# The samples' products in four column groups of TensorE instead of two

## The diff under test

Sample k blocks go to four groups of 32 PE columns (k mod 4) in the projections and in the output projection, and the samples' values go to four groups by sample. The layouts around them follow: `diag`, `pspread` and the columns of `catT` are indexed by four groups, `pick` sums four 0/1 blocks, and the copies out of PSUM take all 128 partitions in one instruction; the fill of `partial` goes.

```diff
--- before.py
+++ after.py
@@ -907,8 +907,7 @@
                     if PICKED[c]:
                         act.wait_ge(part_picked, PICKED[c])
                     act.wait_ge(pick_ready, 1)
-                    nc.scalar.activation(partial[0:32], ps[0:32, piece % 2, :], ACT.Copy)
-                    nc.scalar.activation(partial[64:96], ps[64:96, piece % 2, :], ACT.Copy).then_inc(piece_out, 1)
+                    nc.scalar.activation(partial, ps[:, piece % 2, :], ACT.Copy).then_inc(piece_out, 1)
                 else:
                     nc.scalar.activation(dst[:, m, :], ps[:, piece % 2, :], ACT.Silu if (c, m) == (GB, NT - 1) else fn).then_inc(piece_out, 1)
 
@@ -1129,8 +1128,7 @@
                         if u == late:
                             act.wait_ge(wo_done, 2 * u + 2)
                             act.wait_ge(late_clear, 1)
-                            nc.scalar.activation(partial_late[0:32], ps[0:32, 4:6, :], ACT.Copy)
-                            nc.scalar.activation(partial_late[64:96], ps[64:96, 4:6, :], ACT.Copy).then_inc(act_step, 1)
+                            nc.scalar.activation(partial_late, ps[:, 4:6, :], ACT.Copy).then_inc(act_step, 1)
                         if u < TILES:
                             t = TILE_ORDER[0][u]
                             act.wait_ge(x_added, u + 1)
@@ -1255,8 +1253,7 @@
             dve.wait_ge(rel_ready, 1)
             V.tensor_copy(relrep[0:BUCKETS + 1], wide(relx[0:BUCKETS + 1, :], [BUCKETS + 1, NB, HEADS], 1)).then_inc(rel_ready, 1)
             dve.wait_ge(consts_in, 32)
-            V.memset(partial, 0.0)
-            V.tensor_tensor(pick, ident[:, 32 - NB:32], ident[:, 96 - NB:96], ALU.add).then_inc(pick_ready, 1)
+            V.tensor_reduce(pick, ident.rearrange("p (g c) -> p c g", g=4)[:, 32 - NB:32, :], AX.X, ALU.add).then_inc(pick_ready, 1)
             dve.wait_ge(brow_done, 1)
             V.tensor_copy(brow[0:HEADS], ps[0:HEADS, 4:6, :].rearrange("p a b -> p (a b)")[:, 0:ROWW]).then_inc(brow_ready, 1)
             V.tensor_copy(dbias[0:32], ps[0:32, 6, 0:NDEC]).then_inc(brow_ready, 1)
@@ -1463,13 +1460,13 @@
                     dve.wait_ge(act_step, DECODE_EXPED)
                     link(V.reciprocal(dstat[0:32, 2:3], dstat[0:32, 1:2]))
                     link(V.tensor_scalar(dlog[0:32], dlog[0:32], dstat[0:32, 2:3], None, ALU.mult))
-                    V.tensor_scalar(diag[0:32].rearrange("p (g q h) -> p q g h", g=2, q=4), ident[0:32, 0:32].rearrange("p (q g h) -> p q g h", q=4, g=2),
+                    V.tensor_scalar(diag[0:32].rearrange("p (g q h) -> p q g h", g=4, q=2), ident[0:32, 0:32].rearrange("p (q g h) -> p q g h", q=2, g=4),
                                     dlog[0:32, NDEC - 1:NDEC], None, ALU.mult).then_inc(decode_step, 1)
                 if s == DECODE0 + 3:
                     dve.wait_ge(sample_step, PROBS_TURNED)
                     for t in range(2):
-                        V.tensor_copy(at(13888 + 256 * t, 4 * 68).rearrange("p (q r) -> p q r", q=4)[:, :, 0:64].rearrange("p q (g c) -> p q g c", g=2)[:, :, :, 0:4],
-                                      ps[:, 7, 288 + 32 * t:288 + 32 * t + 32].rearrange("p (q g h) -> p q g h", q=4, g=2)).then_inc(decode_step, 1)
+                        V.tensor_copy(at(13888 + 256 * t, 2 * 132).rearrange("p (q r) -> p q r", q=2)[:, :, 0:128].rearrange("p q (g c) -> p q g c", g=4)[:, :, :, 0:4],
+                                      ps[:, 7, 288 + 32 * t:288 + 32 * t + 32].rearrange("p (q g h) -> p q g h", q=2, g=4)).then_inc(decode_step, 1)
 
             for u in range(UNIT[QB, 0], UNITS + 1):
                 s = 2 * u
@@ -1519,15 +1516,13 @@
 
             def sample_attended():
                 dve.wait_ge(sample_step, ATTENDED)
-                for g in range(2):
-                    r_ = slice(64 * g, 64 * g + 32)
-                    V.tensor_copy(dheads[r_], ps[r_, 1, :]).then_inc(decode_step, 1)
+                V.tensor_copy(dheads, ps[:, 1, :]).then_inc(decode_step, 2)
 
             def sample_columns():
                 dve.wait_ge(sample_step, HEADS_TURNED)
                 for h in range(HEADS):
-                    last = V.tensor_copy(catT[:, h, SEQ:TOK].rearrange("p (q g) -> p q g", q=4),
-                                         ps[:, 3, h * P:(h + 1) * P].rearrange("p (g r) -> p r g", g=2)[:, h:h + 16:4, :])
+                    last = V.tensor_copy(catT[:, h, SEQ:TOK].rearrange("p (q g) -> p q g", q=2),
+                                         ps[:, 3, h * P:(h + 1) * P].rearrange("p (g r) -> p r g", g=4)[:, h:h + 8:4, :])
                 last.then_inc(cat_ready, 1)
 
             def combine(l, t):
@@ -1869,9 +1864,9 @@
                         last = T.matmul(ps[:, piece % 2, 0:HALF], w1v[:, slot, k, m * P:(m + 1) * P], hT[:, k, part * HALF:(part + 1) * HALF],
                                         start=(k == 0), stop=(k == KC - 1))
                     elif m == NT:
-                        r_ = slice(64 * (k % 2), 64 * (k % 2) + 32)
+                        r_ = slice(32 * (k % 4), 32 * (k % 4) + 32)
                         last = T.matmul(ps[r_, piece % 2, :], hT[:, k, TOK - 32:TOK], w1v[:, slot, k, :],
-                                        start=(k < 2), stop=(k >= KC - 2))
+                                        start=(k < 4), stop=(k >= KC - 4), tile_position=(0, 32 * (k % 4)))
                     else:
                         last = T.matmul(ps[:, piece % 2, :], hT[:, k, m * P:(m + 1) * P], w1v[:, slot, k, :],
                                         start=(k == 0), stop=(k == KC - 1))
@@ -2029,16 +2024,16 @@
                 for i in range(2):
                     pe.wait_ge(ring_in[VALUE_SLOTS[i]], CACHE_IN)
                 pe.wait_ge(vrow_in, 16)
-                for q in range(4):
+                for q in range(2):
                     for t in range(2):
-                        for g in range(2):
-                            b = 2 * q + g
-                            T.matmul(ps[64 * g:64 * g + 32, 1, :], pspread[:, t, 32 * b:32 * b + 32], kvv[:, VALUE_SLOTS[b // 4], b % 4, t, :],
-                                     start=(q == 0 and t == 0), stop=False, skip_group_check=True)
+                        for g in range(4):
+                            b = 4 * q + g
+                            T.matmul(ps[32 * g:32 * g + 32, 1, :], pspread[:, t, 32 * b:32 * b + 32], kvv[:, VALUE_SLOTS[b // 4], b % 4, t, :],
+                                     start=(q == 0 and t == 0), stop=False, skip_group_check=True, tile_position=(0, 32 * g))
                 for h in range(HEADS):
-                    for g in range(2):
-                        last = T.matmul(ps[64 * g:64 * g + 16, 1, h * DH:(h + 1) * DH], diag[0:32, 16 * g:16 * g + 16], vrow[0:32],
-                                        start=False, stop=True, skip_group_check=True)
+                    for g in range(4):
+                        last = T.matmul(ps[32 * g:32 * g + 8, 1, h * DH:(h + 1) * DH], diag[0:32, 8 * g:8 * g + 8], vrow[0:32],
+                                        start=False, stop=True, skip_group_check=True, tile_position=(0, 32 * g))
                 last.then_inc(sample_step, 1)
 
             def sample_heads_turned():
```

## The program it belongs to

```python
h = rmsnorm(x, norm_mix[layer])
proj = jnp.dot(h, w_in[e])                       # 1024 -> 7 parts of 512
qa, ka, va, qb, fb, ib, gb = jnp.split(proj, PROJ_SPLITS, axis=-1)
oa = dilated_attention(qa, ka, va, win_k_prev[e], win_v_prev[e], pos0, rel_bias)   # samples: over a cache
ob, s_fin = hgrn2(qb, fb, ib, gb, hgrn_prev[e], lb_all[e], hgrn_gnorm[e])
mix = jnp.dot(jnp.concatenate([oa, ob], -1), w_out[e])
x = x + mix
...
h = rmsnorm(x, norm_ffn[layer])
x = x + hier_moe(h, ...)     # top-1 of 4 groups, top-2 of 8 experts; 32 experts a layer
```

## The kernel as it stood

| | |
|---|---|
| median of 3 runs | 1499.63 us (1499.25 to 1505.31) |
| profiled execution: its time, its span | 1500.89 us, 1499.1 us |
| TensorE busy | 1278.8 us, 85% |
| VectorE, ScalarE, GpSimd busy | 363.6, 250.4, 83.0 us |
| HBM read, written | 479.75 MB, 36.56 MB |
| chain that ended last: TensorE, DMA, VectorE, ScalarE | 52%, 40%, 3%, 2% |
| matmul instructions of the samples at the changed lines | L1873 x48, L2036 x32, L2040 x16, L2133 x32 |

### Its profile

The page is one execution under the profiler, slowest core; times in us unless marked ns, Lnnn a source line. Parts: engine busy times, 40 slices in busy tenths (PEclk is TensorE's granted clock), DMA queues, the critical chain, the costliest instruction groups (busy, mean ns, idle before and its releaser), DMA issues.

```text
span 1499.1 us, 14478 instructions
## 1 busy us (share of the span) xinstructions
PE 1278.8 (85%) x5836; PEld 619.9 (41%) x5836; DVE 363.6 (24%) x831; ACT 250.4 (17%) x444; POOL 83.0 (6%) x100
## 2 busy tenths in 40 slices
PE   6998989999999976878788888998978887877875
PEld 3687865644453322322223233853323322232221
DVE  2055467531251000110001004651001000010006
ACT  3243443332210000000000001520000000000002
POOL 1000000000000010000000000000000000000000
PEclk9999999999999998999999999989999998999998
DMA  9335546624289999999999999449999999999994
GB/s 348 92 68 179 163 149 210 170 87 185 84 328 391 426 412 410 430 427 424 429 426 426 426 424 414 168 182 394 426 427 429 428 427 427 428 426 426 424 420 191
DMA packets 74382, 492.93 MB, mean 329 GB/s; under 512 B 16829, under 2 KB 21597, under 8 KB 48726
## 3 DMA queue, kind: packets, MB, share of 16 engines
q1 hardware_dynamic: 57792, 449.35, 73.3%
q0 software_dynamic: 13536, 36.97, 7.3%
q10 hardware_dynamic: 3006, 5.97, 1.1%
HBM read 479.75 MB, written 36.56 MB: 344 GB/s over the span
## 4 chain that ended last, share of the span: by engine, by line
PE 52%; DMA 40%; DVE 3%; issue 2%; ACT 2%; SPq 0%; ACTq 0%; DVEq 0%
DMA ring<-in_moe_w 38%; PE ps L2198 20%; PE ps L1869 6%; PE ps L1876 5%; PE ps L2128 3%; PE ps L2222 3%; PE ps L2296 1%; PE ps L2187 1%; PE ps L2250 1%; PE ps L2211 1%; DMA ring<-in_w_in 1%; PE ps L1918 1%; PE ps L2434 1%; PE ps L1899 1%; DVE arena L1333 1%
## 5 line engine op out<-in xcount | busy, mean ns | idle before, releaser
L2198 PE MATMUL ps<-ring,arena 128*64 128x512 f32 x1920 | 467.8, 643 | 124.7 <-DMA ring<-in_moe_w 124.2
L2198 PEld LDWEIGHTS ps<-ring,arena 128*64 128x64 f32 x1920 | 149.0, 147 | 437.2 <-issue 266.4
L2222 PE MATMUL ps<-ring,arena 128*64 128x512 f32 x896 | 205.2, 611 | 26.6 <-issue 13.3
L1747 DVE TENSOR_TENSOR arena<-arena,ps 128x512 f32<-128x512 f32 x32 | 22.0, 687 | 782.6 <-ACT arena L1169 782.6
L2222 PEld LDWEIGHTS ps<-ring,arena 128*64 128x64 f32 x896 | 75.0, 141 | 137.7 <-issue 124.5
L1869 PE MATMUL ps<-arena,ring 128*128 128x260 f32 x512 | 121.8, 398 | 0.9 <-ACT arena L901 0.9
L1169 ACT ACTIVATE arena<-ps 128x512 f32<-128x512 f32 x32 | 19.1, 597 | 552.8 <-PE ps L2198 552.8
L1869 PEld LDWEIGHTS ps<-arena,ring 128*128 128x128 f32 x512 | 100.3, 199 | 19.0 <-issue 1.7
L1175 ACT ACTIVATE arena<-ps,arena 128x1024 f32<-128x1024 f32 x32 | 35.7, 1114 | 323.0 <-PE ps L2222 303.6
L1876 PE MATMUL ps<-ring,arena 128*128 128x512 f32 x192 | 88.2, 606 | 0.7 <-DMA ring<-in_w_in 0.7
L809 POOL DMA_INDIRECT arena<-hn_rows,arena x30 | 30.6, 1019 | 535.0 <-PE ps L2382 506.0
(11 more groups left out here) (311 smaller groups left out, 1028.6 us busy)
## 6 DMA issues: line engine op xcount, KB each, us to landing
ring<-in_moe_w SPq DMA_DIRECT2D x88, 4096.0 KB, 23.1
arena<-in_moe_w SPq DMA_DIRECT2D x12, 2048.0 KB, 17.5
ring<-in_w_in SPq DMA_DIRECT2D x7, 2048.0 KB, 19.6
y_rows<-c_zero POOLq DMA_DIRECT2D x2, 4160.0 KB, 17.6
ring<-in_moe_w SPq DMA_DIRECT2D x4, 2048.0 KB, 18.4
ring<-y_rows SPq DMA_DIRECT2D x8, 1024.0 KB, 15.1
arena<-in_x_prompt SPq DMA_DIRECT2D x8, 512.0 KB, 5.9
ring<-in_w_out SPq DMA_DIRECT2D x2, 2048.0 KB, 12.7
```

Source lines behind the costliest of these rows:

```text
L2198: last = T.matmul(ps[r_, 2 + j, :], xgT[:, k, r_], w[:, k, :], start=(k == 0), stop=(k == KC - 1))
L2222: last = T.matmul(ps[r_, 5 + c, :], hactT[:, k, r_], w[:, k, c * 512:(c + 1) * 512], start=(k == 0), stop=(k == FC - 1))
```

## On the chip

New time over old: 0.9914, so faster.

The changed kernel takes 1487.53 us (median of 4 runs, 1483.48 to 1489.12); the kernel before, run beside it, 1500.81 us (4 runs, 1499.25 to 1505.31). The ratio is 0.9914, 95% interval 0.9887 to 0.9942, that is 8.7 to 17.0 us less.

A forecast was written before the change was run, and what follows sets the result against it. The prediction took TensorE to bound the front up to about 434 us and expert weights the rest; savings on the samples' products summed to 10.3 us, giving 1489.3 us, between 1486 and 1498.5 us.

The forecast's parts named there:

- TensorE bounds the front, and the weight stream keeps what it gains: Up to about 434 us TensorE sets the pace; time the front loses should move the whole expert weight stream and the end.
- Sixteen of the samples' instructions in four rounds of 0.43 us instead of eight: Samples' products: four column groups side by side instead of two; first projection saves 1.72 us, values 3.44 us.
- 0.86 us for the second half of the second projection's samples: Second projection, second half of the samples' products: four groups instead of two were to save 0.86 us.
- left out the first half: First halves of second and third projections lie beside VectorE and ScalarE chain pieces; nothing counted for them.
- The two instructions of one k step might hold back the groups behind them: Rival for the samples' products: concurrency stays at two, time near 1499.6 us; within 0.5% was given 0.28.
- Slower, if four streams did not overlap at all: Rival: each round of two becomes two rounds, about 1520 us; slower by over 0.5% was given 0.08.
- The merged copies count nothing: Copies merged on ScalarE and VectorE, and the dropped fill, lie beside the chain: no gain.

## Looking back

### Why the prediction was right, and where a term was not

**The main cause.** The samples' products in four groups of 32 columns run four at a time where they had run two at a time, on stretches of TensorE that, but for one place, no other engine's work hides. With each part changed alone, and the clock at 2.4 GHz, the stages shrank by 1.71 us (first projection), 0.41 us (second), 0.84 us (third), 3.42 us (attention values) and 3.41 us (output projection): 9.8 us in all. The three parts alone took 3.8, 5.0 and 3.0 us off the median of 1500.46 us, 11.8 us together (in the order values, projections, output projection; the last is not clear of noise); each interval holds its stage sum (3.42, 2.96 and 3.41 us).

**TensorE bounds the front, and the weight stream keeps what it gains.** What the front, up to the first expert product, loses in time should move the stream of expert weights and the end by as much. Held for the changed kernel: the first product of the experts starts at 421.36 us instead of 433.86, 12.5 us earlier, and the span is 12.0 us shorter. The stage behind, in which waits for weights take 38% of the whole span before and after, kept the head start. It does so only within some us, though: from the first expert product to the end it is 1065.2 us before and 1065.7 us after, but 1068.9 us in the profiled execution with the values alone changed and 1069.0 us in that with the projections alone.

**Sixteen of the samples' instructions in four rounds of 0.43 us instead of eight.** With one instruction of each group to a round, the products should take half as long. Held: 1.85 us where 3.56 had stood, and 3.57 us for the values where 6.99 had stood.

**The term that was mis-sized: 0.86 us for the second half of the second projection's samples.** It gave 0.41 us. Before, TensorE came to the attention product behind that half at 264.21 us, 0.8 us after VectorE's copy that it needs had ended (0.28 us long, from 263.13 us). After, it would be there 0.85 us sooner, and so it waits 0.19 us for that copy; the four products behind the wait then stand on the chain for 0.68 us instead of 0.45. The chain at this place runs through VectorE, through the logits of attention (L1350), their row maxima (L1351) and that copy (L1362), until TensorE may go on (L1941):

```profile
255.88 0.69 DVE arena L1350
...
256.59 0.69 DVE arena L1351
257.28 0.21 DVE arena L1362
257.49 0.14 issue
257.62 0.68 PE ps L1941 x4
```

The prediction had left out the first half because VectorE's work stood beside it, but had not asked where the next piece of VectorE's work ends once TensorE is faster. With this the sum is 9.8 us and not 10.3.

**The two instructions of one k step might hold back the groups behind them.** That would have kept two at a time. They do not hold them back. With the k blocks of one group put next to each other, so that four instructions of a group came in a row, the second half of the output projection still took 1.94 us against 1.92. With eight in a row the values took 8.79 us instead of 3.57, some twenty rounds of 0.43 us. So there is a reach: four in a row lie within it and eight do not.

**Slower, if four streams did not overlap at all.** Did not happen: TensorE's weight loads come four to a round of 0.43 us.

**The merged copies count nothing.** Held: with the copies as changed and only the order of products turned, the values lost 5.2 us; with the values alone changed, where no copy of ScalarE changes and two of VectorE merge, the products' own 3.42 us appeared and no more; and with the output projection alone changed, where two ScalarE copies of 1.01 us became one, its two halves of products (3.63 to 1.92 us each) make up the whole 3.41 us.

**1489.3 us, between 1486 and 1498.5 us.** The median is 1487.53 us, 13.3 us under the runs beside it where the stages explain 9.8; the interval of 8.7 to 17.0 us holds both. The difference of 3.5 us is not shown to be the change's, and that the median came within 1.8 us of the forecast is in part luck: forecast and measurement stand on different medians of the kernel before (1499.63 and 1500.81 us), and the single runs of the changed kernel lie 5.6 us apart. In the two profiled executions TensorE's pace alone differs in several places: the first sixteen full-width products, ahead of any changed product, took 9.22 us before and 7.13 us after (the view reads a clock of 1.00 for both, so why is not shown), and the first half of the output projection ran at 0.50 of the clock after and at 1.00 before. That half ran below the full clock in both profiled executions with all parts changed (0.50, and 0.61 with the order turned) and at 1.00 in the four others. Whether the change moves these phases on average stays open.

### What to carry to other kernels

Products that use 32 columns of TensorE are worth spreading over all four groups, neighbours in program order to different groups: the stage goes down with the number of groups, here from 3.56 to 1.85 us for sixteen instructions. Four instructions of one group in a row cost nothing here, eight in a row cost 5.2 us. Each term counts only down to the next engine's work beside it, so look for what would end the wait second, not only for what ends it now. Read a gain of under one per cent from stages at the same granted clock, not from one pair of spans.

### What the runs showed of the hardware

TensorE does not keep to program order across column groups. If each product had to start no earlier than the one before it, the values group by group (eight instructions of a group one after another) would need 8 + 7 + 7 + 7 = 29 rounds of 0.43 us, 12.5 us; they took 8.79 us at the full clock. The second half of the output projection with its k blocks in the order 0, 4, 1, 5, 2, 6, 3, 7 (four instructions of a group one after another) would need 13 rounds, 5.6 us, and took 1.94 us. The Trainium skill, "TensorE: Matmul & The Clock Gate", section "The mechanism", says that matmuls start and end strictly in program order and only weight loads are pulled forward; the two lengths differ from that, and here the measurement decides.

The rows also fit one size of the reach. With the values group by group, the weight loads of the first four rounds are 2, 1, 1 and 1, and in the fifth round there are 3: the next group begins when four of the eight have run. The whole then takes 8 + 4 + 4 + 4 = 20 rounds, 8.6 us, beside the 8.79 us measured; and where a group has only four in a row, all four groups begin at once, eight loads in the first round. Both come out if up to four unfinished instructions of a group let later ones pass, and a fifth holds back all behind it. This is a reading of two orders; no run tried five, six or seven in a row.

Equal waits of TensorE were followed by different clocks: after 1.2 us of waiting for ScalarE, and sixteen short products, the output projection's samples ran at 1.2 GHz in the execution of after and at 2.4 GHz in that of before and of the kernel with the output projection alone changed.
